# Attention steps: the low half of the transposed probabilities is made ahead of the next step's row maximum

**Profiler page.** One profiled execution on the slowest core, in us unless ns is written; L12 is line 12 of the kernel. 1 busy time (PEld: TensorE's weight loads), 2 busy tenths in 40 slices (PEclk: granted clock), 3 DMA queues, 4 the chain that ended last, 5 costly groups with the idle time before them and its releaser, 6 DMA issues. The chain is left out here.

```text
span 2385.8 us, 33928 instructions
## 1 busy us (share of the span) xinstructions
PE 2257.1 (95%) x12000; PEld 1959.3 (82%) x12000; DVE 1502.4 (63%) x2381; ACT 1191.1 (50%) x1721; POOL 510.0 (21%) x296
## 2 busy tenths in 40 slices
PE   5999999999999999999997999799999999995998
PEld 3788888888888888888875888689898999894887
DVE  3576575765757658576586347557866786667444
ACT  4534434344343443434434234276787678767322
POOL 0132231322313223132220200112212221220300
PEclk9999999999999999999998999899999999997999
DMA  7111221112211122211107555111111111114654
GB/s 284 36 53 51 65 59 65 52 51 65 58 66 52 51 65 58 66 53 51 56 27 256 150 164 182 44 36 54 53 62 45 54 53 62 45 54 144 217 157 143
DMA packets 165414, 200.04 MB, mean 84 GB/s; under 512 B 51096, under 2 KB 125976, under 8 KB 162200
## 3 DMA queue, kind: packets, MB, share of 16 engines
q1 hardware_dynamic: 155336, 174.53, 23.5%
q10 hardware_dynamic: 9792, 23.07, 2.8%
q0 software_dynamic: 144, 0.52, 0.1%
HBM read 166.11 MB, written 31.98 MB: 83 GB/s over the span
## 5 line engine op out<-in xcount | busy, mean ns | idle before, releaser
L955 PE MATMUL ps<-u_hi,w_hi 128*128 128x512 f32 (+1 forms) x1464 | 532.9, 364 | 0.0
L955 PE MATMUL ps<-u_hi,w_lo 128*128 128x512 f32 (+1 forms) x1464 | 519.0, 355 | 0.0
L955 PE MATMUL ps<-u_lo,w_hi 128*128 128x512 f32 (+1 forms) x1464 | 517.7, 354 | 0.0
L955 PEld LDWEIGHTS ps<-u_hi,w_lo 128*128 128x128 f32 x1464 | 276.2, 189 | 39.9
L955 PEld LDWEIGHTS ps<-u_lo,w_hi 128*128 128x128 f32 x1464 | 277.0, 189 | 35.3
L955 PEld LDWEIGHTS ps<-u_hi,w_hi 128*128 128x128 f32 x1464 | 276.4, 189 | 35.3
L1633 POOL TENSOR_TENSOR o_w_lo<-o_w_raw,o_w_hi 128x1024 fp32r<-128x1024 f32 x48 | 138.9, 2895 | 670.6 <-ACT o_w_hi L1648 670.6
L1903 PE MATMUL ps<-u_hi,o_w_hi 128*128 128x426 f32 (+2 forms) x640 | 238.5, 373 | 14.0 <-POOL o_w_lo L1633 9.3
L573 ACT ACTIVATE probs<-probs,neg_max 128x640 f32<-128x640 f32 (+1 forms) x160 | 122.9, 768 | 249.9 <-DVE neg_max L776 248.8
L1903 PE MATMUL ps<-u_hi,o_w_lo 128*128 128x426 f32 (+2 forms) x640 | 237.8, 372 | 0.0
L1903 PE MATMUL ps<-u_lo,o_w_hi 128*128 128x426 f32 (+2 forms) x640 | 237.6, 371 | 0.0
(11 more groups left out here) (192 smaller groups left out, 4385.3 us busy)
## 6 DMA issues: line engine op xcount, KB each, us to landing
y_tile<-y_scratch SPq DMA_DIRECT2D x72, 512.0 KB, 5.0
w_stage<-in_w_even SPq DMA_DIRECT2D x63, 512.0 KB, 3.7
o_w_raw<-in_w_odd SPq DMA_DIRECT2D x48, 512.0 KB, 3.6
ada_piece<-in_w_ada SPq DMA_DIRECT2D x20, 1024.0 KB, 5.7
wout_raw<-in_w_out SPq DMA_DIRECT2D x16, 1024.0 KB, 9.7
y_scratch<-h_backward SPq DMA_DIRECT2D x16, 512.0 KB, 2.7
h_scratch<-h_tile ACTq DMA_DIRECT2D x18, 256.0 KB, 2.3
h_tile<-h_scratch ACTq DMA_DIRECT2D x18, 256.0 KB, 2.9
```

The lines of the kernel that those rows point to most:

```text
L955: last = nc.tensor.matmul(ps[:, bank(j, g), 0:t - f], w[:, slot, c * P:(c + 1) * P], x[:, c, f:t], start=(c == 0 and n == 0), stop=(c == K ...
```

**Timings so far.**

| what | before |
|---|---|
| median of 3 runs | 2388.96 us (2388.09 to 2391.47) |
| the profiled execution, its own time | 2387.58 us |
| its span | 2385.8 us |
| TensorE matmuls busy | 2257.1 us (95%) |
| VectorE busy | 1502.4 us (63%) |
| ScalarE busy | 1191.1 us (50%) |
| GpSimd busy | 510.0 us (21%) |
| TensorE clock granted, mean | 0.984 of full speed |

**Task.**

```python
s_win = einsum("bqhd,brqjhd->bhqrj", q_r, k_win) + bias
s_ctx = einsum("bqhd,bkhd->bhqk", q_r, k_ctx)
s = concatenate([s_win, s_ctx], axis=-1)
p = softmax(s, axis=-1)
y = einsum(p_win, v_win) + einsum(p_ctx, v_ctx)
y_b = y * silu(z[..., OFF_BG:E_IN])
y_lat = concatenate([y_a, y_b]) @ w_out          # y_a: gated convolution branch
```

**Modification.** VectorE's program order within a step: the low half of step s is issued before the row maximum of step s + 1 instead of after it. No instruction is added or taken out, and no other engine's program is changed.

```diff
                 for s in range(STEPS):
+                    turn_lo(i, s)
                     if s + 1 < STEPS:
                         row_max(i, s + 1)
-                    turn_lo(i, s)
-                    if s + 1 < STEPS:
                         normalise(i, s + 1, link)
                     for j, g, c0, c1 in pieces(s, last):
                         if c1 == KC:
```

**Outcome.** Change in run time: +1.3%.

The kernel after takes 2420.31 us (median of 4 runs, 2419.84 to 2421.44) against 2388.6 us of the kernel before on the same chip: 31.7 us slower, a ratio of 1.0132 with a 95% interval of 1.0119 to 1.0146.

What follows compares the result with a forecast made beforehand. TensorE was taken to bound the whole program (busy 95%) and the attention steps. Losses of 20 us in seven pairs, plus 1 and 5 us in the last, sum to 26 us: 2415 us, range 2400 to 2427.

Steps and rivals of the forecast that it cites:

- The chain of the forecast: Attention step shown: 1.62 + 0.8 + 2.58 = 5.0 us from transpose to transpose after the change, against 3.9 before.
- The steps of the kind that was costed at 0.4 us: Steps with 640 keys and a 256-column filler, three in each of seven pairs: interval 4.6 us becomes 5.0.
- What the low half gains sooner: Low half ends 0.75 us sooner where ScalarE is ready; what weighing gains, the next transpose loses, with no filler between.
- no loss with a 512-column filler: Attention steps with a 512-column filler: the filler makes the interval 7.19 us, so the 5.0 us chain costs nothing.
- The two steps behind VectorE's branch work: Two 640-key, 256-column-filler steps per pair behind convolution and gate work, where the order already ties: 0.8 us lost each.
- Step 14: One of the three 640-key steps per pair with a 256-column filler, not behind convolution or gate work: 0.4 us lost.
- Step 17: A step of 256 keys; such steps were claimed to stay as they are, with no loss.
- The last pair: Last pair of heads: two 640-key steps with 256-column fillers lose 1 us, eight steps with half fillers lose 5 us.
- eight steps with half fillers: In the last pair: intervals of 4.0 to 4.6 us become 5.0, a loss of 5 us together.
- The rival of the forecast: TensorE recovers 5.7 us of low-half waits and some in the last pair, normalisation in time: 2383 us; chance of faster 0.04.

**Why the prediction was right, and where it mis-sized its terms.**

The forecast was 2415 us in a range of 2400 to 2427, slower; measured were 2420.31 us. The predicted loss was 26 us, the measured one 31.7. Below, a step's interval is the time from its transposes on TensorE to those of the next step; a filler is the projection work between a step's transposes and its weighing of the values, with matmuls of 512 columns, or of 256 in every third step; the high half (ScalarE) and the low half (VectorE) are the two parts of the transposed probabilities. A pair of heads has 20 steps, counted from 0, and there are eight pairs, the last with half fillers or none from step 8 on.

**The main cause.** VectorE works in program order. With the low half in front, the next step's row maximum starts behind transposes, high half and low half, and exponential, normalisation and the next transposes hang on it. In a step with a short filler this chain is 5.01 us (measured) against the 4.59 us that the step takes in the kernel before, and TensorE stands. What shows it is the length of the low half: with it cut from five blocks to one, in both orders, the new order cost 7.2 us instead of 31.7. The wait for ScalarE's high half, alone in front of the maximum, cost 6.1 us.

**The chain of the forecast held.** It was summed as 1.62 us to the end of the high half, 0.8 for the low half, and 2.58 from the start of the maximum to the end of the normalisation: 5.0 us. The trace of the kernel after has 1.62, 0.77 (0.03 to start and 0.74), and 2.57, and with 0.05 us to TensorE's start it is 5.01. The steps of the kind that was costed at 0.4 us, 2 and 8, lost 0.42 and 0.43.

**What the low half gains sooner was lost again, as forecast.** The waits of TensorE's matmul queue for the low half fell from 4.3 to 3.2 us in the first seven pairs; those for the normalised probabilities rose from 6.2 to 19.9 us. No filler lies between weighing and the next transposes.

**The step that failed: no loss with a 512-column filler.** This was true where VectorE is on time (steps 0, 1, 3, 4, 7, 9, 10 and 13 lost nothing or gained 0.1 us) and false where it is late. Step 6 lost 0.70 us and step 12 lost 0.44, together 8 us in seven pairs that the sum had at zero. In the kernel after, VectorE finishes the output that stands before step 6's low half 4.9 us behind the transposes, because the first tap (one of three multiplications) of step 5's convolution, L759, took 2.42 us beside a GpSimd split (the low half of a weight chunk) of 2.40 us:
```profile
620.50 2.40 POOL L470 TENSOR_TENSOR w_lo<-w_stage,w_hi 128x1024 fp32r<-128x1024 f32 x1 [0.82 <-ACT w_hi L526]
620.62 2.42 DVE L759 TENSOR_SCALAR conv_out<-conv_in,conv_w 128x256 f32<-128x256 f32 x1
...
625.21 0.82 DVE L788 TENSOR_TENSOR probs_t<-ps,probs_t 128x640 fp32r<-128x640 f32 x1
625.95 0.81 DVE L776 CUSTOM_DVE_ANT_0 probs<-ps,bias_tile 128x640 f32<-128x640 f32 x1
...
628.57 0.53 PEld L978 LDWEIGHTS ps<-ident,probs 128*128 128x128 f32 x5 [1.17 <-DVE probs L783]
```
Counted from step 6's transposes (620.31 us), the low half starts at 4.90 us; then come 0.74, 2.57 and 0.05: the interval is 8.26 us, more than the 7.2 of a full filler. With that one GpSimd split cut to an eighth the tap took 0.48 us, and step 6 took 7.09 us in the new order and 7.20 in the old: the loss of that step was gone, and the kernel took 2412.02 and 2385.54 us, in one run each. Step 12 looks alike in the trace (an output instruction of 1.89 us beside a split, then a normalisation of 1.47 us beside GpSimd's mask, where both take 0.29 and 0.55 elsewhere), but no run took those away, so there it is read and not shown.

**The other terms.** The two steps behind VectorE's branch work were put at 0.8 us each. Step 5 lost 1.20: with the new order only in steps that had lost nothing, step 4 among them, and the old one in step 5, it still lost 0.64, which VectorE's delay carries over, so by difference 0.56 are its own. Step 11 lost 0.44, like a plain short step. Step 14, put at 0.4, lost nothing, since the modulation row's small matmuls already make it 5.21 us. Step 17, with 256 keys, was put at zero and lost 0.27. Per pair that is 3.5 us instead of 2.8, 24.3 instead of 20 in seven pairs. The last pair lost 8.1 us instead of 6. Its eight steps with half fillers lost 4.8 us together where 5 were forecast, but in part by luck: their intervals before were 3.3 to 5.7 us and not 4.0 to 4.6, the losses ran from -0.1 to 1.9, and the largest, step 9 (3.56 to 5.46 us), was in part a lower clock (below). What the sum missed there lay elsewhere: step 5 lost 1.5 us, step 6 lost 0.6, and the three steps of 256 keys from 16 to 18, put at zero, lost 1.0.

**The rival of the forecast**, that weighing would win its waits back and the normalisation still come in time (2383 us), had the right gain in kind, 1.1 us in seven pairs, and did not happen: in the short steps the normalisation did not come in time, as the later maximum moved the next transposes.

**What to carry to other kernels.**

In an in-order queue, put first what the next step's longest chain starts with, not what a consumer asks for first: here the row maximum opens a chain of 2.6 us to the next transposes, and the low half only feeds a matmul that a filler already covers. Cost such a swap as an interval from transposes to transposes, once with the engine on time and once as late as the trace shows it, for a step that is safe by 2 us with VectorE on time lost 0.7 us with VectorE held up. Also follow a delay into the next step: slack in one step hides it from TensorE but hands it on to a shorter one.

**What the runs showed of the hardware.**

VectorE's instructions that read only SBUF, the on-chip memory, were held up for as long as GpSimd's split ran: the convolution's first tap, of 256 columns, took 2.42 us as tensor_scalar and 2.55 us as scalar_tensor_tensor with two SBUF operands, beside a split of 2.40 us, and 0.48 us once the split was 0.46 us. As tensor_scalar it ended 0.14 us behind the split both times. An addition that reads one operand from PSUM, where the matmul results lie, took 0.42 us beside a split in step 12, as elsewhere. The Trainium skill, "SBUF — State Buffer", section "Who interferes with whom", says that a VectorE instruction with two SBUF inputs contends with a GpSimd instruction that reads SBUF, that tensor_scalar can enter modes that do too, and that the port pair is locked for the whole instruction and not shared; these rows agree.

The granted clock fell in one execution beside a short stand of TensorE. Ahead of the transposes of step 9 in the last pair of the kernel after, TensorE stood 1.77 us for the probabilities (their normalisation took 1.44 us there, beside GpSimd's mask), and the granted clock was half (0.50, its 1.2 GHz level) in the stretch behind the stand. Columns: stretch, length, busy us (and instructions) of PE, PEld, DVE, ACT, POOL, then the granted clock, DMA share and GB/s:
```profile
1247.50:1250.00 2.50, 2.21 (x19) 2.01 (x18) 2.25 (x5) 0.71 (x1) 0.00 (x0) 1.00 0.16 61
1250.00:1253.00 3.00, 1.23 (x10) 0.83 (x8) 1.98 (x5) 1.30 (x3) 2.20 (x2) 0.92 0.11 40
1253.00:1254.50 1.50, 1.50 (x7) 1.50 (x8) 0.83 (x3) 0.14 (x1) 0.00 (x0) 0.50 0.00 0
1254.50:1257.00 2.50, 2.50 (x18) 2.50 (x17) 1.56 (x3) 0.87 (x2) 0.20 (x1) 0.72 0.00 0
1257.00:1260.00 3.00, 2.23 (x15) 1.74 (x15) 2.04 (x7) 1.70 (x4) 0.90 (x1) 1.00 0.00 0
```
TensorE was busy 1.23 of the 3.00 us in which the clock fell (mean 0.92), and ran the 256-column matmuls behind it every 0.21 us where the full clock has them every 0.12. In the profile of the new order with the first tap in its other form, TensorE stood 1.77 us in the same place, the clock stayed at 1.00, and step 9 took 4.90 us instead of 5.46. So about 0.6 us of this one step are the clock's. The same stand came with a fall in one execution and without one in another, so that the stand causes the fall is not shown. Nor is such a fall bound to the new order: in the run that kept the old order in the whole last pair, the clock was 0.51 from 1262.0 to 1265.5 us, and step 15 took 4.32 us instead of 3.29.
